# Streaming the moving columns of six projection blocks in turn from two token halves, in pieces of 64 to 2

## The chip, the cores and the metric

The kernel runs on one core of a Trainium2 chip. The metric is the device time of one execution in microseconds, as the median over runs. All numbers of the trace come from one profiled execution.

## What is computed

The reference is four blocks in a row on one sequence of 256 tokens with 2048 features, all in float32: a state space mixer, a sparse latent attention mixer, a gated MLP and a stick-breaking attention. Only the first one is touched here, and of it only its input projection:

```python
def ssd_mixer(x, w_in, conv_w, conv_b, dt_bias, a_log, d_skip, norm_g, w_out):
    b, L, _ = x.shape
    proj = x @ w_in
    z, xbc, dt = jnp.split(proj, [SSD_D_INNER, SSD_D_INNER + SSD_CONV_DIM], -1)
    xbc = jax.nn.silu(causal_depthwise_conv(xbc, conv_w, conv_b))
    ...
    return yg.astype(x.dtype) @ w_out
```

Here x is 256 x 2048, SSD_D_INNER is 4096, and w_in has 4096 columns for z, 4096 for the x part of xbc, 2048 for its B and C parts and 64 for dt.

## The kernel before

Every large product is made from operands split in two: a float32 value is rounded to a head of type float32r, and the rest (value less head) is kept as a second float32r tile. A product is then three matmuls: head by head, head by rest, rest by head. TensorE adds the three, over all parts of the contraction, in G, four PSUM banks of 512 float32 columns.

The weights come in units of 128 x 1024 float32 (512 KB). SyncE fetches a unit into one of four RAW buffers, ScalarE casts it into the head half of a slot (line 1074), VectorE subtracts and writes the rest half (line 1502), and TensorE uses it. The slots are W0, W1, W2 and, while the first mixer runs, WY24 and WY28, which lie in the tile YY (the profile drops the numbers: W and WY). The class `Plan` lists units, blocks and slots; `unit` in each engine's program walks the list, and small tasks (convolution, decay, gating and so on) are started between units.

A block is 512 columns of the projection: 8 units, each with two of the 16 contraction parts. `("x", g)` and `("z", g)` for g from 0 to 7 alternate. The names at line 768 are: `X`, the tile AA, with the turned input as [128, 16 parts, head and rest, 256 tokens]; `h` and `l`, the 128 x 128 head and rest of the weights, which are loaded (LDWEIGHTS); `o`, 256 columns of a G bank. The moving operand is the 256 tokens of one part, contiguous, 1024 bytes in a partition, and `o` is 256 contiguous float32. A unit has 2 parts x 4 groups of 128 features x 3 = 24 matmuls of 256 columns, a block 192. Line 672 is the helper `mm` that records every matmul (in the changed kernel it is line 679).

The order of the work on TensorE is that of the list of units with the small tasks of the state space part between them: transposes of XG (line 685), products of E with XD, a sum over SZ by ones, products of CT and BT. Blocks write the two halves of G in turn, and a block waits until the block before the last has been read out.

The tile addresses are fixed by hand: AA begins 496 bytes past a multiple of 512, the weight slots and YY 128 bytes past one (`LINES`, `STILL`, `MOVING`). In the output projections the roles are turned: the tokens are loaded and the weights stream, in up to 512 columns.

Of the kernel before, what the change touches and what calls it, by code (L numbers as in the profile page):

```python
# [37 lines left out]
class Plan:  # L38
# [97 lines left out]
    def slots(self):  # L136

        first = {b: us[0] for b, us in self.blocks.items()}
        last = {b: us[-1] for b, us in self.blocks.items()}
        extra = {"y1": (first["bc", 1], last["z", 7] + 1), "z1": (first["bc", 1], last["z", 6] + 1),  # L140
                 "y3": (first["ms", 0], last["gate", 7] + 1), "y5": (first["u5", 0], last["z5", 6] + 1),
                 "x7": (first["k7", 0], last["z7", 3] + 1)}
        for i, (j, n) in enumerate(((1, 12), (2, 1), (2, 6), (2, 11), (3, 2))):
            extra[f"a{i}"] = (self.blocks["o1", j][n], first["ms", 0])
            extra[f"b{i}"] = (self.blocks["o2", j][n], first["v5", 1])
        for i in range(2):
            extra[f"c{i}"] = (self.blocks["o4", 3][2 * i], len(self.units))
        free = [(0, None)]
        self.slot, self.prior, self.turn = {}, {}, {}
        self.slot_end, ready = {}, 0  # L150
        for u, t in self.steps:
            if 0 < u < 3:
                free.insert(0, (u, None))
            for name, (a, z) in extra.items():
                if u == a and t != 1:
                    free.append((name, None))
            free = [x for x in free if x[0] not in extra or u < extra[x[0]][1]]
            while ready < len(self.units):
                fit = [x for x in free if str(x[0])[0] not in "ab" or ready < extra[x[0]][1]]
                if not fit:  # L160
                    break
                free.remove(fit[0])
                self.slot[ready], self.prior[ready] = fit[0]
                self.turn.setdefault((u, t), []).append(ready)
                ready += 1
            if t != 0:
                free.append((self.slot[u], u))
                self.slot_end[self.slot[u]] = u


class Signal:
# [23 lines left out]
def program(nc, A, out, at, bank, counting):  # L195
# [25 lines left out]
    def up(s, *event):  # L221
        s.n += 1
        note(s, event)
        return s.sem, 1
# [9 lines left out]
    def on(*event):  # L234
        if counting:
            return unit_done.sem, 1
        name, n = at[event]
        return signals[name].sem, n
# [103 lines left out]
    def pair_of(u):  # L342
        s = plan.slot[u]
        if s in (0, 1, 2):
            w = (W3M if units[u][0][0] in ("o1", "o2", "o3", "o4") else W3)[s]
            return w[:, 0:UW], w[:, UW:2 * UW]
        if s[0] in "abc":
            w = {"a": WA, "b": WB, "c": WC}[s[0]][int(s[1])]
            return w[:, 0:UW], w[:, UW:2 * UW]
        if s == "x7":  # L350
            return W7[:, 0:UW], W7[:, UW:2 * UW]
        k = 24 if s == "z1" else 28
        return WY[k][:, 0:UW], WY[k][:, UW:2 * UW]
# [313 lines left out]
    def tensor_program():  # L667
# [3 lines left out]
        def mm(o, l, r, start, stop):  # L671
            return e.matmul(o, l, r, start=start, stop=stop, skip_group_check=True)  # L672
# [16 lines left out]
        def unit(u, part=None):  # L689
            b, kts, width, _ = units[u]  # L690
            name, i = b
            us = plan.blocks[b]
            if u == us[0] and plan.before[b] and part != 1:
                e.wait_ge(*on("g_read", plan.before[b]))
            if u == 0:
                e.wait_ge(*on("rest", 0, 0))
            elif part != 1:
                e.wait_ge(*on("rest", u))
            wh, wl = pair_of(u)
            half = 2 * plan.half[b]  # L700
            if name == "k":
                if i == 0:
                    e.wait_ge(*on("ck"))
                wh = wh.rearrange("p (h c n) -> p h c n", h=4, c=2)
                wl = wl.rearrange("p (h c n) -> p h c n", h=4, c=2)
                for h in range(4):
                    o = G[:, half + h // 2, (h % 2) * T:(h % 2 + 1) * T]
                    for c in range(2):
                        mm(o, wh[:, h, c, :], CK[:, c, 0, :], c == 0 and h % 2 == 0, False)
                        mm(o, wh[:, h, c, :], CK[:, c, 1, :], False, False)  # L710
                        last = mm(o, wl[:, h, c, :], CK[:, c, 0, :], False, c == 1)
                last.then_inc(*up(unit_done, "unit", u))
                return
            if name == "v":
                wh = wh.rearrange("p (c m) -> p c m", c=2)
                wl = wl.rearrange("p (c m) -> p c m", c=2)
                for t in range(2):
                    o = G[:, half + t, :]
                    for c in range(2):
                        xh, xl = (CK[:, c, q, t * P:(t + 1) * P] for q in range(2))  # L720
                        mm(o, xh, wh[:, c, :], c == 0, False)
                        mm(o, xh, wl[:, c, :], False, False)
                        last = mm(o, xl, wh[:, c, :], False, c == 1)
                last.then_inc(*up(unit_done, "unit", u))
                return
            X = {"q": CQ, "qi": CQ, "o1": YY, "o2": YY, "o3": YY, "o4": YY}.get(name, AA)
            s, i0, k1 = {"v5": (1, 2, 8), "v7": (2, 0, 10)}.get(name, (0, 8, 0))
            copied = i > i0 or (i == i0 and kts[0] < k1)
            if copied:
                e.wait_ge(*on("copied", s, kts[0] // 2))  # L730
                X = AS
            n = len(kts)
            wh = wh[:, 0:n * width].rearrange("p (k n) -> p k n", k=n)
            wl = wl[:, 0:n * width].rearrange("p (k n) -> p k n", k=n)
            nk = units[us[-1]][1][-1] + 1
            for j, k in enumerate(kts):
                if u == 0 and j == 1:
                    e.wait_ge(*on("rest", 0))
                if name == "bc" and i == 0 and k % 2 == 0:
                    e.wait_ge(*on("xt", k))  # L740
                if name in ("q", "qi") and i == 0 and k == 0:
                    e.wait_ge(*on("cq"))
                if name in ("o1", "o2", "o3", "o4") and i < 2 and k % 4 == 0:
                    e.wait_ge(*on(name + "_in", k // 4))
                if b in (("cq", 0), ("v5", 0)) and k % 4 == 0:
                    e.wait_ge(*on("at1" if name == "cq" else "at2", k // 4, 1 if part is None else part))
                if b == ("q7", 0) and P * k in [c for c, _ in LAST_COLS]:
                    e.wait_ge(*on("at3", k))
                if name in TOKENS:
                    step = 256 if name in ("o1", "o2", "o3", "o4") else 512  # L750
                    cols = range(0, width, step)
                    for t in range(2) if part is None else (part,):
                        xh, xl = (X[:, k, q, t * P:(t + 1) * P] for q in range(2))
                        for x, w in ((xh, wh), (xh, wl), (xl, wh)):
                            for c in cols:
                                last = mm(G[:, half + t, c:c + min(step, width)], x, w[:, j, c:c + min(step, width)],
                                          k == 0 and c == 0 and x is xh and w is wh, k == nk - 1 and x is xl)
                else:
                    for f in range(width // P):
                        o = G[:, half + f // 2, (f % 2) * T:(f % 2 + 1) * T]  # L760
                        h, l = wh[:, j, f * P:(f + 1) * P], wl[:, j, f * P:(f + 1) * P]
                        mm(o, h, X[:, k, 0, :], k == 0 and f % 2 == 0, False)
                        mm(o, h, X[:, k, 1, :], False, False)
                        last = mm(o, l, X[:, k, 0, :], False, k == nk - 1)
            if part != 0:
                last.then_inc(*up(unit_done, "unit", u))
            elif u == us[HALVED[b][1] - 1]:
                last.then_inc(*up(pe_made, "half", b))
# [1623 lines left out]
```

## Time and profile before

| | us |
|---|---|
| median of 2 runs | 2424.04 |
| the runs | 2423.53 and 2424.55 |
| span of the profiled execution, first to last instruction | 2422.2 |
| TensorE busy in it | 2412.6 |
| VectorE busy | 1571.3 |
| ScalarE busy | 1243.8 |

The profiled execution's own time is known as its span; the runs' median is 1.8 us above it. Busy times overlap between engines. A matmul's duration in the trace covers its whole way through the array, so that durations of neighbours overlap; the pace is read from the starts of stretches.

### The profile page before, as it was taken

How to read it: one execution, taken by the hardware profiler on the slowest of the kernel's cores; microseconds unless marked ns; L12 is line 12 of the kernel's file. 1: busy time of each engine (PE TensorE's matmuls, PEld its weight loads, DVE VectorE, ACT ScalarE, POOL GpSimd, SP SyncE). 2: the span in 40 equal slices, each digit the busy share in tenths (PEclk: the TensorE clock that was granted, in tenths of full speed). 3: DMA queues.
4: the chain of work that ended last, by engine and by line, in shares of the span. 5: the costliest groups of instructions: out<-in, count | busy, mean ns of one | idle time of the engine just before them, and what ended most of it. 6: DMA issues, size and time to landing. Idle time of an engine off the chain costs nothing.

```text
span 2422.2 us, 45365 instructions
## 1 busy us (share of the span) xinstructions
PE 2412.6 (100%) x19584; PEld 2336.7 (96%) x19584; DVE 1571.3 (65%) x2104; ACT 1243.8 (51%) x1427; POOL 88.8 (4%) x68
## 2 busy tenths in 40 slices
PE   9999999999999999999999999999999999999998
PEld 9999999999999999999988899999999999999998
DVE  6778888865577766665575556656655555555556
ACT  5446665654364565554464445445444445455463
POOL 0001000100031000000000000000000000000002
PEclk9999999999999999999999999999999999999999
DMA  8666666657755655547657666666655576655645
GB/s 258 197 194 185 207 189 186 187 182 246 235 164 165 192 166 149 161 152 243 222 193 240 196 198 194 194 185 196 182 188 190 188 239 204 184 173 173 192 157 183
DMA packets 265048, 467.90 MB, mean 193 GB/s; under 512 B 18512, under 2 KB 68240, under 8 KB 262928
## 3 DMA queue, kind: packets, MB, share of 16 engines
q1 hardware_dynamic: 264704, 464.74, 61.9%
q8 instruction: 154, 2.52, 0.4%
q14 instruction: 46, 0.38, 0.0%
q10 hardware_dynamic: 144, 0.26, 0.0%
HBM read 452.16 MB, written 4.26 MB: 188 GB/s over the span
## 4 chain that ended last, share of the span: by engine, by line
PE 98%; DVE 1%; DMA 1%; ACT 0%; issue 0%; ACTq 0%
PE G L672 91%; PE M L672 5%; PE M L685 1%; DMA RAW<-in_ssd_w_in 1%; DVE W2m L1502 0%; DVE W0m L1502 0%; DVE E L1585 0%; ACT W0m L1074 0%; DVE E L1626 0%; DVE SZ L1656 0%; DVE E L1587 0%; DVE W L1498 0%; ACT L1154 0%; DVE W L1502 0%; DVE W1m L1502 0%
## 5 line engine op out<-in xcount | busy, mean ns | idle before, releaser
L672 PE MATMUL G<-AA,W 128*128 128x256 f32 x7908 | 936.7, 277 | 0.6 <-DVE AA L1506 0.4
L672 PEld LDWEIGHTS G<-AA,W 128*128 128x128 f32 x7908 | 914.7, 188 | 5.6 <-issue 3.5
L1502 DVE TENSOR_TENSOR W<-RAW,W 128x1024 fp32r<-128x1024 f32 (+1 forms) x445 | 556.0, 1252 | 361.1 <-ACT W L1074 359.9
L1074 ACT CAST W<-RAW 128x1024 fp32r<-128x1024 f32 (+1 forms) x445 | 463.7, 1047 | 457.1 <-PE G L672 447.7
L672 PE MATMUL G<-AA,WY 128*128 128x256 f32 x2508 | 304.2, 277 | 0.0
L672 PEld LDWEIGHTS G<-AA,WY 128*128 128x128 f32 x2508 | 293.0, 188 | 1.7 <-issue 1.2
L1502 DVE TENSOR_TENSOR WY<-RAW,WY 128x1024 fp32r<-128x1024 f32 (+1 forms) x112 | 140.9, 1260 | 73.8 <-ACT WY L1074 73.8
L672 PE MATMUL G<-W0m,YY 128*128 128x256 f32 x1512 | 183.7, 276 | 0.4 <-DVE W0m L1502 0.2
L672 PE MATMUL G<-W1m,YY 128*128 128x256 f32 x1512 | 183.1, 276 | 0.1
L672 PE MATMUL G<-W,YY 128*128 128x512 f32 x792 | 181.3, 389 | 0.0
L672 PE MATMUL G<-W2m,YY 128*128 128x256 f32 x1488 | 180.4, 276 | 0.0
L672 PEld LDWEIGHTS G<-W,YY 128*128 128x128 f32 x792 | 148.4, 188 | 30.7
L672 PEld LDWEIGHTS G<-W0m,YY 128*128 128x128 f32 x1512 | 176.9, 188 | 1.0 <-DVE W0m L1502 0.8
L672 PEld LDWEIGHTS G<-W1m,YY 128*128 128x128 f32 x1512 | 176.6, 188 | 0.8 <-DVE W1m L1502 0.6
L672 PEld LDWEIGHTS G<-W2m,YY 128*128 128x128 f32 x1488 | 174.0, 188 | 0.2
L1074 ACT CAST WY<-RAW 128x1024 fp32r<-128x1024 f32 (+1 forms) x112 | 116.2, 1043 | 100.2 <-PE G L672 98.6
L1502 DVE TENSOR_TENSOR W1m<-RAW,W1m 128x1024 fp32r<-128x1024 f32 x63 | 78.5, 1246 | 77.0 <-ACT W1m L1074 76.9
L1502 DVE TENSOR_TENSOR W2m<-RAW,W2m 128x1024 fp32r<-128x1024 f32 x62 | 76.9, 1240 | 68.9 <-ACT W2m L1074 68.6
L1502 DVE TENSOR_TENSOR W0m<-RAW,W0m 128x1024 fp32r<-128x1024 f32 x63 | 78.2, 1241 | 65.3 <-ACT W0m L1074 65.1
L1074 ACT CAST W1m<-RAW 128x1024 fp32r<-128x1024 f32 x63 | 66.2, 1050 | 82.6 <-PE G L672 78.7
L1074 ACT CAST W0m<-RAW 128x1024 fp32r<-128x1024 f32 x63 | 66.2, 1051 | 80.9 <-PE G L672 80.8
L1074 ACT CAST W2m<-RAW 128x1024 fp32r<-128x1024 f32 x62 | 65.2, 1052 | 80.2 <-PE G L672 78.5
(301 smaller groups left out, 2387.4 us busy)
## 6 DMA issues: line engine op xcount, KB each, us to landing
RAW<-in_a_w_in SPq DMA_DIRECT2D x192, 512.0 KB, 4.0
RAW<-in_ssd_w_in SPq DMA_DIRECT2D x160, 512.0 KB, 4.4
RAW<-in_b_w_in SPq DMA_DIRECT2D x128, 512.0 KB, 4.0
RAW<-in_dsa_w_in SPq DMA_DIRECT2D x72, 512.0 KB, 3.6
RAW<-in_ssd_w_out SPq DMA_DIRECT2D x64, 512.0 KB, 4.8
RAW<-in_dsa_w_out SPq DMA_DIRECT2D x64, 512.0 KB, 4.1
RAW<-in_a_w_out SPq DMA_DIRECT2D x64, 512.0 KB, 3.7
RAW<-in_b_w_out SPq DMA_DIRECT2D x32, 512.0 KB, 3.7
```

Of the source, the lines that this page charges most:

```text
L672: return e.matmul(o, l, r, start=start, stop=stop, skip_group_check=True)
L685: return e.transpose(o, i, idn)
L1074: e.copy(wh[:, 0:n], RAW[:, v % NR, 0:n]).then_inc(*up(cast_done, "cast", v))
L1502: e.tensor_tensor(wl[:, 0:n], RAW[:, v % NR, 0:n], wh[:, 0:n].bitcast(F), ALU.subtract).then_inc(*up(rest_done, "rest", v))
```

## The change

Two things are added and three operands are put through one of them. `ORDERS` gives six blocks a piece length: 64 for x of group 2, 32 for z of group 2, 16 and 8 for x and z of group 3, 4 and 2 for x and z of group 4. `turned` views 256 contiguous columns as two halves of 128 and walks them in pieces: n columns of the first half, n of the second, the next n of the first, and so on. The moving operand and the result are walked alike, so each token's result lands where it did before. Blocks that are not in the table keep their contiguous walk.

```diff
+ORDERS = {("x", 2): 64, ("z", 2): 32, ("x", 3): 16, ("z", 3): 8, ("x", 4): 4, ("z", 4): 2}
+
+
+def turned(ap, n):
+    return ap.rearrange("p (a b c) -> p b a c", a=2, c=n) if n else ap
...
                     for f in range(width // P):
                         o = G[:, half + f // 2, (f % 2) * T:(f % 2 + 1) * T]
                         h, l = wh[:, j, f * P:(f + 1) * P], wl[:, j, f * P:(f + 1) * P]
-                        mm(o, h, X[:, k, 0, :], k == 0 and f % 2 == 0, False)
-                        mm(o, h, X[:, k, 1, :], False, False)
-                        last = mm(o, l, X[:, k, 0, :], False, k == nk - 1)
+                        o, xh, xl = (turned(a, ORDERS.get(b, 0)) for a in (o, X[:, k, 0, :], X[:, k, 1, :]))
+                        mm(o, h, xh, k == 0 and f % 2 == 0, False)
+                        mm(o, h, xl, False, False)
+                        last = mm(o, l, xh, False, k == nk - 1)
```

All engines have the same instructions in the same order as before. What differs is the form of 1152 matmuls. On TensorE, where the block x of group 2 ends and z of group 2 begins, there stands in the kernel before (WY_72 and WY_71 are the slots WY28 and WY24, E and XD belong to the state space part):

```order
109 L672 MATMUL M<-E_80,XD 64x256
110 L672 MATMUL M<-E_80,XD 64x128
111 L672 MATMUL G<-AA,WY_72 128x256 x24
112 L672 MATMUL G<-AA,WY_71 128x256 x24
113 L672 MATMUL M<-E_80,XD 64x256
```

and in the changed one, at the same place on TensorE:

```order
109 L679 MATMUL M<-E_80,XD 64x256
110 L679 MATMUL M<-E_80,XD 64x128
111 L679 MATMUL G<-AA,WY_72 128x2x2x64 x24
112 L679 MATMUL G<-AA,WY_71 128x4x2x32 x24
113 L679 MATMUL M<-E_80,XD 64x256
```

Nothing moved; the 256 columns became 2 x 2 x 64 in the last unit of one block and 4 x 2 x 32 in the first of the next.

## Rows read from the trace of the kernel before

**Rows 1.** The page: TensorE's busy time, and its granted clock in 40 slices.
```profile
PE 2412.6 (100%) x19584; PEld 2336.7 (96%) x19584; DVE 1571.3 (65%) x2104; ACT 1243.8 (51%) x1427; POOL 88.8 (4%) x68
...
PEclk9999999999999999999999999999999999999999
```

**Rows 2.** The page: the chain that ended last, by engine and by line.
```profile
PE 98%; DVE 1%; DMA 1%; ACT 0%; issue 0%; ACTq 0%
PE G L672 91%; PE M L672 5%; PE M L685 1%; DMA RAW<-in_ssd_w_in 1%; DVE W2m L1502 0%; DVE W0m L1502 0%; DVE E L1585 0%; ACT W0m L1074 0%; DVE E L1626 0%; DVE SZ L1656 0%; DVE E L1587 0%; DVE W L1498 0%; ACT L1154 0%; DVE W L1502 0%; DVE W1m L1502 0%
```

**Rows 3.** Busy time by stretch: blocks z1, x2, z2, x3, z3, x4, z4, x5.
```profile
core 0: us, PE busy (x) PEld busy (x) DVE busy (x) ACT busy (x) POOL busy (x), PEclk, DMA share, GB/s
170.89:195.57 24.68, 24.68 (x216) 24.10 (x215) 21.51 (x31) 13.35 (x13) 5.55 (x3) 1.00 0.70 209
195.57:220.03 24.46, 24.46 (x218) 23.99 (x217) 18.03 (x32) 16.58 (x15) 0.00 (x0) 1.00 0.54 161
220.03:244.72 24.69, 24.69 (x217) 24.11 (x215) 23.25 (x33) 13.25 (x13) 5.55 (x3) 1.00 0.68 196
244.72:269.18 24.46, 24.46 (x219) 23.99 (x217) 18.03 (x32) 16.58 (x15) 0.00 (x0) 1.00 0.57 189
269.18:293.87 24.69, 24.69 (x217) 24.11 (x216) 23.26 (x33) 13.26 (x13) 5.54 (x3) 1.00 0.71 209
293.87:318.33 24.46, 24.46 (x219) 23.99 (x218) 17.97 (x32) 16.58 (x15) 0.00 (x0) 1.00 0.58 177
318.33:343.01 24.68, 24.68 (x216) 24.10 (x215) 23.38 (x34) 13.21 (x13) 5.55 (x3) 1.00 0.67 195
343.01:367.47 24.46, 24.46 (x218) 23.99 (x217) 17.69 (x31) 16.57 (x15) 0.00 (x0) 1.00 0.58 191
```

**Rows 4.** Timeline of TensorE in blocks bc2 and bc3, with nothing between.
```profile
start us, us, engine line op out<-in xcount [idle before <-releaser]
...
64.11 8.32 PE L672 MATMUL G<-AA,W 128*128 128x256 f32 x72
72.27 5.60 PE L672 MATMUL G<-AA,WY 128*128 128x256 f32 x48
77.71 8.32 PE L672 MATMUL G<-AA,W 128*128 128x256 f32 x72
```

**Rows 5.** Timeline of TensorE in the last attention: streams of 384 and 128 columns.
```profile
2031.00 0.33 PE L672 MATMUL M<-SPH,TGR 128*128 128x384 f32 x1
2031.17 0.34 PE L672 MATMUL M<-SPL,TGR 128*128 128x384 f32 x1
2031.35 0.22 PE L672 MATMUL M<-SPH,ONR 128*128 128x128 f32 x1
2031.40 0.28 PE L672 MATMUL M<-SPL,ONR 128*128 128x128 f32 x1
```

**Rows 6.** Timeline of TensorE: 512 columns of W, loaded operand from YY or AA.
```profile
1274.17 11.09 PE L672 MATMUL G<-W,YY 128*128 128x512 f32 x48
1285.10 11.36 PE L672 MATMUL G<-W,AA 128*128 128x512 f32 x48
1296.29 33.97 PE L672 MATMUL G<-W,YY 128*128 128x512 f32 x149
```

**Rows 7.** Timeline of TensorE in the second mixer: plain float32 products.
```profile
835.81 0.81 PE L672 MATMUL M<-PT,VVB 128*128 128x256 f32 x4
836.46 0.82 PE L672 MATMUL M<-SC,VVB 128*128 128x256 f32 x4
```

**Rows 8.** Groups by line in the six blocks' stretch: busy us, mean ns, idle before.
```profile
L672 PE MATMUL G<-AA,W 128*128 128x256 f32 x698 | 83.8, 278 | 0.0
L672 PE MATMUL G<-AA,WY 128*128 128x256 f32 x456 | 54.6, 277 | 0.0
L1502 DVE TENSOR_TENSOR W<-RAW,W 128x1024 fp32r<-128x1024 f32 x30 | 39.8, 1333 | 14.8 <-ACT W L1074 14.8
L1074 ACT CAST W<-RAW 128x1024 fp32r<-128x1024 f32 x30 | 30.8, 1046 | 23.2 <-PE G L672 23.0
...
L1626 DVE TENSOR_TENSOR E<-E,CB 128x1536 f32<-128x1536 f32 x6 | 10.5, 1751 | 0.0
...
L1618 DVE TENSOR_TENSOR XD<-M,dtT 128x512 f32<-128x512 f32 x6 | 4.1, 684 | 0.0
```

**Rows 9.** Timeline of TensorE in blocks x2 and z2, around the state space part.
```profile
215.66 1.57 PE L672 MATMUL M<-E,XD 128*64 128x256 f32 x16
217.16 5.75 PE L672 MATMUL G<-AA,WY 128*128 128x256 f32 x48
222.84 1.57 PE L672 MATMUL M<-E,XD 128*64 128x256 f32 x16
```

## The prediction

> **What bounds the kernel now.** I read the page's shares first: TensorE is busy 2412.6 us of a 2422.2 us span, and the granted clock stands at 9 (90% or more of full speed) in all 40 slices [rows 1]. Then the chain of waits: 98% of it is TensorE, 91% the matmuls of line 672 that write G [rows 2]. So what a matmul in G gains or loses comes out at the end one for one, and what the other engines do is cover. The median of the runs shown is 2424.04 us, the profiled execution's span 2422.2; I take the 1.8 us between them as lying around the span, and count differences from 2424.0.
>
> Next, the stretches of the table of windows that hold the six blocks, and the block on either side. They last 24.46 us for an x block and 24.69 (24.68 the last) for a z block, at clock 1.00, the 2.4 GHz level [rows 3]. Six of them make 3 x 24.46 + 2 x 24.69 + 24.68 = 147.44 us. In each of them stand 192 matmuls of 256 columns and some small ones of the state space part.
>
> What one such matmul takes is read from starts, not from durations (a duration of 275 ns overlaps the next two). Where nothing else runs on TensorE, 72 matmuls take 72.27 - 64.11 = 8.16 us and 48 take 77.71 - 72.27 = 5.44 us: 113.33 ns each, both from W and from WY [rows 4]. The clock alone would give 256 / 2.4 = 106.67 ns; the measured pace is that times 17/16. Is the sixteenth a price of a matmul or of a column? The matmuls on SPH and SPL answer: 384 columns go in 2031.17 - 2031.00 = 0.17 us, 128 columns in 2031.40 - 2031.35 = 0.05 [rows 5], and 512 columns in (1285.10 - 1274.17) / 48 = 227.7 ns [rows 6]. By 0.443 ns a column these would be 0.170, 0.057 and 226.7. So the loss goes with the columns, 6.67 ns in 256, and not with the number of matmuls. All of these operands are contiguous.
>
> **The change part by part.** Nothing is added, removed or moved: the same 1152 matmuls (6 blocks of 8 units of 24) stand in the same places, with the same waits, weights and results at the same addresses; only the sequence of columns inside a matmul differs, on the moving side and in G alike. At the measured pace they are 1152 x 113.33 = 130.6 us. What can change is the time of a column, and the hand-overs to other matmuls.
>
> *The pace.* The trace of before has no matmul whose columns come in pieces, so I bound it. From below: the whole sixteenth is lost somewhere on the way of the columns, and if another sequence avoided it, 1152 x 6.67 = 7.7 us would go. From above, by the nearest rows: four matmuls on PT and VVB (two of 256 columns and two of 128, 768 in all) take 836.46 - 835.81 = 0.65 us, or 0.85 ns a column, about twice the 0.443 [rows 7]; a stream at half pace exists here. If all six blocks ran at it, 1152 x 113.3 = 130.6 us would be added. Between these ends the size of a piece matters. A piece costs nothing as long as it holds at least as many columns as are fetched or written together; call that number U. Below it the time of a matmul is 113.3 x U / n, where n is the piece. The six sizes then add, at 192 x 113.33 = 21.76 us a block: nothing for U up to 2; 21.8 for U = 4 (the block of 2 alone doubles); 21.8 x (1 + 3) = 87 for U = 8; 21.8 x (1 + 3 + 7) = 239 for U = 16. A second form is a fixed price p for each jump from one half to the other: 256/n pieces for n = 64, 32, 16, 8, 4, 2 are 252 in a set of six, 246 more than now, times 192 matmuls is 47,232 jumps, so 0.42 ns (one column's time at 2.4 GHz) would be 20 us, and 1.03 ns is where 2% (48.5 us, about what a measurement of this kernel can tell from no change) is reached.
>
> I take zero. Reasons: the pace does not depend on where a stream lies or how long it is [rows 4, 5]; and on VectorE, the nearest rows with an operand that jumps back, E with CB (384 columns read four times) takes 1751 ns for 1536 columns and XD 684 for 512, so 1024 columns more cost 1067 ns, 1.04 a column, with the jumps in it [rows 8]. That is another engine, hence weak.
>
> The Trainium skill bears on just this, and speaks on both sides. Its "Advanced Engine Details and Errata", section Memory Cachelines, says of PSUM that lines are 8 bytes and that "Any non-contiguous AP significantly slows down matmuls", but also that it is pairs of neighbours that should be contiguous; of SBUF that lines are 16 bytes and two hits on one are enough. By the pairs the sum stays at 2424, since the smallest piece is two neighbours of four bytes; by the blunt sentence all six blocks would be slower, which is rival 4. No row here shows a matmul in pieces, so neither is borne out.
>
> *The phase against the weights.* Where the loaded operand lies can move the pace a little: with the weights from YY 512 columns take 227.7 ns, from AA (1296.29 - 1285.10) / 48 = 233.1 [rows 6]. The changed walk meets the weight load otherwise. At 5.4 ns a matmul either way that is 1152 x 5.4 = 6.2 us. I take none.
>
> *Hand-overs.* Behind the small matmuls the pace is slower for a while: the 48 matmuls from 217.16 to 222.84 take 118.3 ns each, that is 0.24 us over [rows 9]. There are six such places in a pair of blocks (two of XG, two of E with XD, one of SZ, one of CT), 18 in all, so at 0.24 us some 4.3 us hang on this catching up, and I leave them as they are.
>
> *Cover.* ScalarE's casts wait for G's matmuls to free a slot (23.0 us of waiting for W in the window), and VectorE waits for the casts (14.8) [rows 8]; both run ahead, so a slower TensorE makes nobody else late and a gain of 6% in a unit of 2.72 us stays inside what they have left. TensorE's own idle time before G's matmuls is 0.0 us in the window, so no wait for weights lies there to be lengthened.
>
> The sum is 2424.0 + 0 = 2424.0 us.
>
> **The rivals.**
> 1. Pairs are too small (U = 4): only the block in pieces of 2 is slower, from 113 to 227 ns a matmul, or every jump costs up to 1 ns. Time 2424 + 21.8 = 2446; the second form gives up to 2472. For it: the stream shows no spare, it already runs a sixteenth under the clock. Against: a half-pace stream is seen only where each column is passed slowly from the start.
> 2. Slower: columns are fetched in groups of 16 (U = 16), for which the sixteenth lost per column speaks: one time of 17 for each 16 columns, 7.08 ns a group. A piece of 8, 4 or 2 then fetches a whole group each time: 227, 453 and 907 ns a matmul in z3, x4 and z4. Time 2424 + 239 = 2663. Groups of 8 give 2424 + 87 = 2511. It decides for over 2% from U = 8. Against it: a loss per group says nothing of how much of a group must be used.
> 3. The sixteenth disappears: 106.67 ns, time 2416. For it: both halves lie 512 bytes apart and the order of addresses is new. Against: no row that differs in address, tile or length runs under 113.3.
> 4. Any jump slows a matmul to half pace whatever the piece, also at 64: 2424 + 130.6 = 2555. It is the mechanism that the skill's sentence on PSUM above would have; the half-pace row [rows 7] has contiguous operands, so it only gives the price.
> That the change does not do what it says is excluded: the forms of the instructions have the pieces in them.
>
> **How the numbers follow.** Forecast 0.54; rival 1 0.24; rival 2 0.15; rival 3 0.04; rival 4 0.03. The forecast's own range is 2417 to 2431 (phase and hand-overs, 6.2 to 7 us). The range for 8 in 10 takes in rival 3's end and rival 1 with both forms: 2416 to 2475; only rivals 2 and 4 lie outside, 0.18. Faster by over 2% would need 48.5 us of a possible 7.7: 0.01. Slower by over 2%: rivals 2 and 4, 0.18. Within 2%: the other 0.81.
>
> **What would show it.** The starts in the six stretches: at 113.3 ns in undisturbed stretches, and each block 24.5 to 24.7 us as the blocks of x5 and z5 beside them. Durations stay at 275 ns. Rival 1 shows z4 alone at 46 us; rival 2 shows z3, x4 and z4 at rising lengths (46, 90 and 177 us); rival 3 shows blocks of 23.2; rival 4 all six at 46. The forecast is wrong if any stretch of 24 matmuls has a pace off 113 by more than 6 ns, or if the time leaves 2417 to 2431.

## The result: 2440.85 us, a ratio of 1.0069

The changed kernel takes 2440.85 us (2440.72 to 2440.98, 2 runs) against 2424.04: 1.0069 times the time before, with a 95% interval of 1.0052 to 1.0085, 16.8 us more. That is within the 2% named in the prediction and clear of noise. The forecast was no change.

The page of the profile after, its head and the chain by engine, beside [rows 1, 2]:

```profile
span 2439.7 us, 45365 instructions
...
PE 2429.1 (100%) x19584; PEld 2352.8 (96%) x19584; DVE 1571.3 (64%) x2104; ACT 1244.6 (51%) x1427; POOL 87.1 (4%) x68
...
PE 95%; DVE 2%; DMA 1%; ACT 1%; issue 1%; POOL 0%; SPq 0%; ACTq 0%; POOLq 0%
```

Only TensorE is busy longer, by 16.5 us, and the span is longer by 17.5; the busy times of the other engines are within 2 us of what they were. Busy time by stretch after, the blocks z1, x2, z2, x3, z3, x4, z4 and x5, which answer to [rows 3]:

```profile
170.99:195.68 24.69, 24.69 (x216) 24.11 (x215) 21.52 (x31) 13.37 (x13) 5.55 (x3) 1.00 0.70 210
195.68:220.14 24.46, 24.46 (x218) 23.99 (x217) 18.03 (x32) 16.57 (x15) 0.00 (x0) 1.00 0.54 160
220.14:245.97 25.83, 25.83 (x217) 25.24 (x215) 23.50 (x34) 13.26 (x13) 5.51 (x3) 1.00 0.69 206
245.97:271.65 25.68, 25.68 (x219) 25.20 (x218) 19.07 (x32) 16.56 (x15) 0.00 (x0) 1.00 0.56 178
271.65:298.31 26.66, 26.66 (x217) 26.06 (x215) 22.08 (x33) 13.38 (x13) 5.49 (x3) 1.00 0.70 215
298.31:325.20 26.89, 26.89 (x218) 26.39 (x217) 20.01 (x33) 16.76 (x15) 0.00 (x0) 1.00 0.50 143
325.20:360.03 34.83, 34.83 (x216) 34.15 (x215) 21.91 (x34) 13.56 (x13) 4.39 (x3) 1.00 0.56 170
360.03:384.55 24.52, 24.52 (x218) 24.05 (x217) 16.74 (x28) 16.49 (x15) 0.00 (x0) 1.00 0.45 127
```

The first column behind the stretch is its length. Against the same blocks before, x2 (pieces of 64) is longer by 0.00 us, z2 (32) by 1.14, x3 (16) by 1.22, z3 (8) by 1.97, x4 (4) by 2.43 and z4 (2) by 10.15, together 16.91; x5, contiguous again, by 0.06. Divided by 192 matmuls these are 0, 6, 6, 10, 13 and 53 ns each. The granted clock is 1.00 in all of them. In what follows "a block is longer" means against 24.46 us for an x block and 24.69 for a z block, and per matmul means that difference divided by 192.

Starts show it as well, in the timeline of TensorE after, in z3 (pieces of 8) and z4 (pieces of 2):

```profile
282.29 6.14 PE L679 MATMUL G<-AA,WY 128*128 128x256 f32 x48
288.26 3.15 PE L679 MATMUL G<-AA,W 128*128 128x256 f32 x24
...
334.92 8.22 PE L679 MATMUL G<-AA,WY 128*128 128x256 f32 x48
342.97 8.21 PE L679 MATMUL G<-AA,W 128*128 128x256 f32 x48
```

48 matmuls take 5.97 us in z3 (124 ns each) and 8.05 us in z4 (168 ns), where [rows 4] show 113.33.

### The profile page after: what moved, and what is told of

It reads as the page before. It is cut to its first block, busy times and chain, and to the rows that moved or that the text cites. A ratio compares the mean times of both kernels' runs of the same rounds, so it can differ in the third digit from the quotient of the medians.

```text
span 2439.7 us, 45365 instructions
## 1 busy us (share of the span) xinstructions
PE 2429.1 (100%) x19584; PEld 2352.8 (96%) x19584; DVE 1571.3 (64%) x2104; ACT 1244.6 (51%) x1427; POOL 87.1 (4%) x68
## 4 chain that ended last, share of the span: by engine, by line
PE 95%; DVE 2%; DMA 1%; ACT 1%; issue 1%; POOL 0%; SPq 0%; ACTq 0%; POOLq 0%
PE G L679 89%; PE M L679 5%; PE M L692 1%; DMA CSB<-cs_scratch 1%; DMA RAW<-in_ssd_w_in 1%; DVE W L1510 0%; ACT W L1082 0%; DVE W1m L1510 0%; DVE E L1593 0%; DVE E L1634 0%; DVE E L1595 0%; POOL YT L2290 0%; DVE TT L2220 0%; DVE WY L1510 0%; DVE W0m L1510 0%
## 5 line engine op out<-in xcount | busy, mean ns | idle before, releaser
L679 PE MATMUL G<-AA,W 128*128 128x256 f32 x7908 | 946.8, 278 | 1.2 <-DVE W L1510 0.7
L679 PEld LDWEIGHTS G<-AA,W 128*128 128x128 f32 x7908 | 924.3, 188 | 6.2 <-issue 3.5
L679 PE MATMUL G<-AA,WY 128*128 128x256 f32 x2508 | 311.1, 281 | 0.0
L679 PEld LDWEIGHTS G<-AA,WY 128*128 128x128 f32 x2508 | 299.6, 188 | 1.7 <-issue 1.2
```

## The experiments

Each looks at one profiled run, mostly at its blocks x2 to z4. The standard is the contiguous block of the kernel before, 24.46 and 24.69 us, unless another is named.

**Which side.** One run walks only the moving operand in pieces, one only G.

```diff
-                        o, xh, xl = (turned(a, ORDERS.get(b, 0)) for a in (o, X[:, k, 0, :], X[:, k, 1, :]))
+                        xh, xl = (turned(a, ORDERS.get(b, 0)) for a in (X[:, k, 0, :], X[:, k, 1, :]))
```


> Only the moving operand is walked in pieces; G is written contiguously, so the tokens of the six blocks land in another order (the computation is changed there). After the change the six blocks lost, against 113.3 ns a matmul: 0 at 64, 7 at 32, 7 at 16, 12 at 8, 14 at 4, 53 at 2. Theory READ (the loss is on the side that fetches the moving columns): the same six losses come back, time 2441. Rival WRITE (it is on the side that adds into G): all six blocks at 113.3 to 114, time 2424. Rival BOTH (the steps of 7 to 14 ns come from the reads, the 53 ns at pieces of 2 from the writes): the steps stay for 32 to 4, the block of 2 falls to about 127 ns, time 2433.

```diff
-                        o, xh, xl = (turned(a, ORDERS.get(b, 0)) for a in (o, X[:, k, 0, :], X[:, k, 1, :]))
+                        o, xh, xl = turned(o, ORDERS.get(b, 0)), X[:, k, 0, :], X[:, k, 1, :]
```


> Only G is walked in pieces, the moving operand is read contiguously (tokens of the six blocks land in another order, the computation is changed there). READ: six blocks at 113.3, time 2424. WRITE: 113, 121, 120, 125, 127, 167 ns again, time 2441. BOTH: 113.3 for 64 to 4, and 150 to 167 ns at pieces of 2, time 2431 to 2434.

The moving side alone: 2440.48 us. G alone: 2423.63, where the kernel before on the same chip took 2423.78. Stretches z2, x4 and z4 of the first:

```profile
219.97:245.80 25.83, 25.83 (x217) 25.24 (x215) 23.51 (x34) 13.24 (x13) 5.51 (x3) 1.00 0.70 204
...
298.14:325.04 26.90, 26.90 (x219) 26.41 (x218) 20.02 (x33) 16.79 (x15) 0.00 (x0) 1.00 0.50 141
325.04:359.86 34.82, 34.82 (x216) 34.14 (x215) 21.92 (x34) 13.55 (x13) 4.38 (x3) 1.00 0.55 170
```

and z2, x4 and z4 of the second:

```profile
220.20:244.89 24.69, 24.69 (x217) 24.11 (x215) 23.25 (x33) 13.25 (x13) 5.55 (x3) 1.00 0.68 196
...
294.04:318.50 24.46, 24.46 (x219) 23.99 (x218) 18.02 (x32) 16.58 (x15) 0.00 (x0) 1.00 0.57 181
318.50:343.18 24.68, 24.68 (x216) 24.11 (x215) 23.24 (x33) 13.26 (x13) 5.55 (x3) 1.00 0.69 204
```

READ holds to 0.01 us in each block, and G in pieces of 64 to 2 costs nothing (smaller pieces of G were not tried). So the whole loss lies on the side where the moving columns are read.

**Size or place of the block.** The six sizes in the opposite order.

```diff
+ORDERS = {("x", 2): 2, ("z", 2): 4, ("x", 3): 8, ("z", 3): 16, ("x", 4): 32, ("z", 4): 64}
```


> The six sizes in the opposite order of blocks: 2, 4, 8, 16, 32, 64 in x2, z2, x3, z3, x4, z4. If the size of the piece sets the pace: 167, 127, 125, 120, 121, 113 ns, time 2441 again. Rival (the place sets it: x against z blocks, weight slots, or a disturbance that grows from block to block): x2 stays near 113 and z4 stays slowest whatever the size, or the steps change by over 4 ns.

2440.63 us. The blocks are longer by 53, 13, 10, 6, 6 and 0 ns a matmul in x2 to z4 (34.64, 27.13, 26.46, 25.91, 25.62 and 24.72 us): the size sets it.

**All blocks in pieces of 64**, both sides.

```diff
+ORDERS = {(c, g): 64 for g in range(8) for c in "xz"}
```


> All 16 blocks x and z in pieces of 64, both sides as in the change; the reference's result. If pieces of 64 are free, as x2 says: 2424, the ratio to before within 0.2% of 1, all blocks at 113.3 ns. Rival (x2 was free by its place): up to 16 x 1.2 = 19 us more, 2443. A gain below 113.3 would be a surprise to both.

2423.74 us, ratio 1.000 (0.9991 to 1.0010), blocks of 24.46 and 24.69 us. Pieces of 64, turned between these two places, are free, and bring nothing.

**Is it a meeting with the weight load?** Four runs. First AA moved by 256 bytes, then to a multiple of 512, then the weights moved along with it:

```diff
-    AA = place("AA", [P, 16, 2, T], R, line=MOVING)
+    AA = place("AA", [P, 16, 2, T], R, line=240)
```


> AA begins 240 instead of 496 bytes past a multiple of 512, nothing else. Theory PHASE (the steps of 7 to 14 ns come from reads of the moving columns that meet reads of the weights at the same place modulo 512): the contiguous AA blocks change their pace as well (up to 120 ns, 5 to 40 us in all), and the steps at 32 to 4 change by 3 ns or more, up or down. Rival PIECE (a jump costs by itself): contiguous blocks stay at 113.3, the ladder stays 113, 121, 120, 125, 127, 167 within 2 ns, time 2441.

```diff
-    AA = place("AA", [P, 16, 2, T], R, line=MOVING)
+    AA = place("AA", [P, 16, 2, T], R, line=0)
```


> AA begins at a multiple of 512 bytes instead of 496 past one, so that pieces of 64, 32 and 16 columns begin at multiples of 64 bytes; nothing else. Theory LINE (columns are read in lines of some tens of bytes, and a piece costs by the lines that it touches; now each piece of 16 and 32 straddles one more than it needs): z2 and x3 fall from 120-122 to 113-116 ns, z3 (pieces of 8) falls by 3 ns or more, z4 stays at 167; time 2436 to 2438. Rival JUMP (each step to the other half costs, wherever it begins): the ladder stays 113, 121, 120, 125, 127, 167 within 2 ns, time 2441.

```diff
-STILL, MOVING = 128, 496
+STILL, MOVING = 144, 496
...
-    AA = place("AA", [P, 16, 2, T], R, line=MOVING)
+    AA = place("AA", [P, 16, 2, T], R, line=0)
```


> AA at 0 as in the run that lost 68 us, and now also the weight slots and YY 16 bytes on (144 past a multiple of 512 in place of 128), so that the distance between moving columns and weights is that of the kernel before again. Theory DISTANCE (what counts is where the moving reads are against the weight reads): contiguous blocks return to 113.3 ns, x2 too, the ladder stays 121, 120, 124, 127, 167; time 2441, apart from products with other tiles. Rival ALIGNMENT (the beginning of AA by itself costs): contiguous blocks stay at 118 to 119, time about 2490.

At 240 the kernel takes 2440.59 us, contiguous blocks stay at 113.3 ns and the six blocks at the lengths that they had, so PIECE holds and PHASE does not. At 0 the kernel takes 2492.35, and with the weights moved too 2531.51. The timeline of TensorE with AA at 0, a contiguous block:

```profile
65.96 8.70 PE L679 MATMUL G<-AA,W 128*128 128x256 f32 x72
74.50 5.86 PE L679 MATMUL G<-AA,WY 128*128 128x256 f32 x48
```

72 contiguous matmuls take 8.54 us, 118.6 ns each, in place of 113.3; with the weights moved as well 8.64 us, 120.0 ns. The stretches of that run with AA at 0 are z1 (contiguous), z2 (pieces of 32), x3 (16) and x5 (contiguous):

```profile
177.40:203.13 25.73, 25.73 (x216) 25.14 (x215) 20.81 (x31) 13.33 (x13) 5.52 (x3) 1.00 0.70 214
...
228.48:254.32 25.84, 25.84 (x216) 25.25 (x215) 22.59 (x34) 13.33 (x13) 5.51 (x3) 1.00 0.68 204
254.32:280.02 25.70, 25.70 (x218) 25.21 (x217) 19.07 (x32) 16.55 (x15) 0.00 (x0) 1.00 0.55 169
...
369.24:394.61 25.37, 25.37 (x218) 24.89 (x217) 17.59 (x29) 16.56 (x15) 0.00 (x0) 1.00 0.45 137
```

Blocks z2 and x3 are as long as with AA at 496 (25.83 and 25.68 us), but the contiguous blocks have come up to them. Against its contiguous neighbours z2 is longer by 0.11 us and x3 by 0.33, 1 and 2 ns a matmul in place of 6; z3, x4 and z4 (26.46, 27.39 and 35.37 us) lose 4, 11 and 50 ns. So LINE and JUMP both missed this run, and the loss of pieces of 32 and 16 does not add to that of AA at 0: it shows only where a contiguous walk runs at 113.3 ns. Whether the two have one cause was not shown. DISTANCE is refuted, since restoring the distance restored nothing. ALIGNMENT has the pace of the contiguous blocks about right but not the time (about 2490): the first output projection begins at 523.05 us of that run, against 522.50 with AA alone moved, so the further 39 us lie behind the first projection and were not followed. Why 496 and 240 are good places and 0 is not was not settled.

The fourth halves the loads for a given number of columns: 512 columns for each load of weights.

```diff
+LONG = {("x", 2): 256, ("z", 2): 32, ("x", 3): 16, ("z", 3): 8, ("x", 4): 4, ("z", 4): 2}
+def woven(ap, n):
+    return bass.AP(ap.tensor, ap.offset, [list(ap.ap[0]), [n, 256 // n], [256, 2], [1, n]])
...
+                            mm(G[:, half + f // 2, :], h, x, k == 0 and f % 2 == 0, False)
+                            last = mm(G[:, half + f // 2, :], l, x, False, k == nk - 1)
```


> The six blocks stream 512 columns for each load of weights: head and rest of a part (1024 bytes apart) in turn, in pieces of 256 (contiguous), 32, 16, 8, 4 and 2, with 128 matmuls of 512 columns a block in place of 192 of 256 (they compute something else). In 256 columns a load, pieces of 32, 16, 8, 4 and 2 lost 7, 7, 11, 14 and 54 ns. Theory READS (the loss is a matter of the moving reads alone): it doubles in 512 columns, from 226.7 to 240, 240, 249, 254 and 333 ns. Rival LOADS (the loss comes from reads of the moving columns that meet those of a weight load): it stays about the same for each load, 227 to 234 ns for 32 and 16 and about 240 for 4; pieces of 2 in between at 280 to 300. Contiguous: 226.7 in both, or 233 as with the weights in AA.

The contiguous x2 takes 31.74 us for 128 matmuls, and a z block would take 0.23 us more, as elsewhere. Against that z2 (pieces of 32, 32.93 us) is longer by 1.0 us, x3 (16, 33.30) by 1.6, z3 (8, 33.95) by 2.0, x4 (4, 34.19) by 2.5 and z4 (2, 44.80) by 12.8: 7, 12, 15, 19 and 100 ns a matmul of 512 columns. In 256 columns these were 6, 6, 10, 13 and 53. READS asks for twice the loss for a load, LOADS for the same; measured is 1.3 to 1.9 times, near READS for pieces of 16 and 2, near LOADS for 32, between them for 8 and 4. So the loss grows with the columns read and is not set by the loads alone; that a part of it hangs on the loads is not excluded. The distance between the pieces is 1024 bytes here, but that is not what differs: pieces of 16, 4 and 2 at 1024 bytes lose 6, 13 and 53 ns in the next runs.

**Jumps or places.** Pieces of 4, 2 and 16 with other distances between the two pieces:

```diff
+WOVEN = {("x", 2): (4, 64), ("z", 2): (4, 112), ("x", 3): (4, 124), ("z", 3): (4, 132), ("x", 4): (4, 144), ("z", 4): (4, 256)}
+def woven(ap, n, d):
+    return bass.AP(ap.tensor, ap.offset, [list(ap.ap[0]), [n, P // n], [d, 2], [1, n]])
...
+                            xh = xl = woven(xh, *WOVEN[b])
```


> All six blocks in pieces of 4 columns on the moving side alone, with the second half not 128 columns (512 bytes) behind the first, but 64, 112, 124, 132, 144 and 256 in x2, z2, x3, z3, x4, z4 (the head is read in place of the rest too, some columns twice and some not at all, so the six blocks compute something else; G is written contiguously). Theory PLACE (the cost comes from two places a round distance apart): distances off a multiple of 64 columns (112, 124, 132, 144) run at 113 to 116 ns, 64 and 256 at 127 or more; time about 2429. Rival JUMP: all six at 125 to 129 ns, time 2424 + 1152 x 13.5 ns = 2440.

> As the one with pieces of 4, in pieces of 2 columns and distances 64, 112, 126, 130, 136 and 256. PLACE: 126 and 130 (and perhaps 112 and 136) at 113 to 130 ns, 64 and 256 at 167; time 2424 + 2 x 10.3 + up to 14. JUMP: all six near 167 ns, time 2424 + 1152 x 53.5 ns = 2486. LINE sits between: 126 and 130 put both pieces of a pair into lines with other offsets, at most 10 ns of difference.

> As the one with pieces of 4, in pieces of 16 columns and distances 64, 112, 120, 136, 144 and 256. PLACE: 64 and 256 at 120 ns, the others at 113 to 116; time 2426 to 2429. JUMP: all six at 120 ns, time 2424 + 1152 x 6.7 ns = 2432. LINE: multiples of 16 columns (64, 112, 144, 256) at 120, while 120 and 136 differ, since there the two pieces of a pair begin 32 bytes apart within a line.

Pieces of 4: 2436.46 us, a matmul longer by 13, 8, 9, 14, 7 and 13 ns. Pieces of 2: 2483.38, longer by 50 to 53 ns at every distance. Pieces of 16: 2431.52, longer by 6 ns, 10 at 136 columns. PLACE holds nowhere. JUMP holds for pieces of 2, and for pieces of 16 but for the 136, where LINE set 120 and 136 apart and only 136 is; at pieces of 4 the distance matters by up to 7 ns, which neither PLACE nor JUMP has.

**Odd places**, and single columns:

```diff
+WOVEN = {("x", 2): (1, 128), ("z", 2): (2, 127), ("x", 3): (4, 130), ("z", 3): (4, 129), ("x", 4): (8, 130), ("z", 4): (16, 130)}
```


> Moving side alone in pieces, the head read in place of the rest (the six blocks compute something else): x2 pieces of 1 at distance 128, z2 pieces of 2 at 127, x3 pieces of 4 at 130, z3 pieces of 4 at 129, x4 pieces of 8 at 130, z4 pieces of 16 at 130. Theory JUMP (a price for each jump, whatever the place): 2 at 127 keeps 165 to 169 ns, 4 at 130 and 129 keep 121 to 129, 8 keeps 124 to 126, 16 keeps 120; pieces of 1 take twice those of 2, about 330 ns, or 220 at half pace if what limits is a read of one piece every 1.3 ns and more. Rival LINES OF 16 BYTES (the half of the pieces that now crosses a multiple of 16 bytes needs two reads): 2 at 127 rises to 200 ns or more, 4 at 130 and 129 to 145 or more, 8 and 16 rise by 3 ns or less. Time 2424 + 40 + 10 + 6 = 2480 for JUMP.

2462.88 us. The six stretches:

```profile
195.80:219.81 24.01, 24.01 (x218) 23.54 (x217) 17.59 (x31) 16.60 (x15) 0.00 (x0) 1.00 0.54 161
219.81:254.62 34.81, 34.81 (x216) 34.13 (x215) 25.30 (x37) 13.53 (x13) 4.38 (x3) 1.00 0.60 185
254.62:289.81 35.19, 35.19 (x218) 34.55 (x217) 19.93 (x31) 16.90 (x15) 0.00 (x0) 1.00 0.43 124
289.81:324.32 34.51, 34.51 (x215) 33.83 (x215) 21.54 (x32) 13.52 (x13) 4.38 (x3) 1.00 0.49 149
324.32:354.82 30.50, 30.50 (x218) 29.95 (x217) 19.75 (x31) 16.77 (x15) 0.00 (x0) 1.00 0.47 136
354.82:382.31 27.49, 27.49 (x217) 26.89 (x216) 20.77 (x31) 13.32 (x13) 5.50 (x3) 1.00 0.59 188
```

Both theories fall. Pieces of 4 that no longer begin at multiples of 16 bytes (130, 129) lose 56 and 51 ns in place of 13, pieces of 8 lose 31 and of 16 lose 15: crossing a multiple of 16 bytes costs much, more than LINES allowed for 8 and 16, while pieces of 2 at 127 stay at 53. And single columns, each a jump of 512 bytes, are *faster* than a contiguous walk: 24.01 us, against 24.46.

**Short jumps and even steps.**

```diff
+def gapped(ap, n):
+    return bass.AP(ap.tensor, ap.offset, [list(ap.ap[0]), [2 * n, P // n], [n + 4, 2], [1, n]])
...
+                            xh = xl = gapped(xh, ORDERS[b])
```


> The ladder of the change on the moving side alone (head read for rest too, some columns read twice, so the six blocks compute something else), but the second piece lies only 4 columns (16 bytes) behind the end of the first. Theory BREAK (the end of a contiguous run costs, wherever the next one begins): 113, 121, 120, 124, 121 to 128, 164 to 168 ns in x2, z2, x3, z3, x4, z4, time 2440. Rival DISTANCE (only far jumps cost, near ones are read on): 113 to 116 ns for 64 to 4, at most 140 for 2, time 2425 to 2430.

```diff
+STEPS = {("x", 2): 2, ("z", 2): 4, ("x", 3): 8, ("z", 3): 16, ("x", 4): 64, ("z", 4): 128}
+def stepped(ap, s):
+    return ap.rearrange("p (a s) -> p s a", s=s) if s else ap
```


> The moving side alone, column by column with an even step of 2, 4, 8, 16, 64 and 128 columns (8 to 512 bytes) in x2, z2, x3, z3, x4, z4; G contiguous (tokens of the six blocks land in another order, the computation is changed there). Theory RUN (only walks that are made of contiguous runs pay, for each break; single columns are read one by one): all six at 111.7 ns, time 2424 - 2 = 2422. Rival PLACE (a change of the 16 bytes costs): 2 at 113 to 120, 4 and more at 160 ns or above, time 2424 + 5 x 9 = 2470.

Short jumps: 2427.13 us; 64 and 32 lose 5 and 6 ns, 16 and 8 lose 3 and 1, pieces of 4 *gain* 2, pieces of 2 lose 7. BREAK falls; DISTANCE has the time and the pieces of 16 to 2, but not the loss of 64 and 32. (In pieces of 4 this walk reads each second piece again as the first of the next pair.) Even steps: 2512.98 us; steps of 2, 4, 8 and 16 columns lose 113, 119, 104 and 106 ns (half pace), 64 loses 26, and 128, which is the single columns again, gains 2. RUN falls, and PLACE, which asked for 160 ns or more from a step of 4 on and at most 120 for the step of 2, misses the steps of 2, 64 and 128.

**Two readers.** A picture that fits much of this: columns are taken two at a time, the first of each two by one reader, the second by another, and a reader pays when its next column lies in another 16 bytes (4 columns). It is an inference from the runs above; one more run puts it to the test.

```diff
+WALKS = {("x", 2): [[4, 64], [1, 2], [2, 2]], ("z", 2): [[8, 32], [1, 4], [4, 2]],
+         ("x", 3): [[32, 8], [1, 16], [16, 2]], ("z", 3): [[1, 128], [130, 2]],
+         ("x", 4): [[16, 16], [1, 4], [4, 4]], ("z", 4): [[128, 2], [1, 64], [64, 2]]}
+def walked(ap, w):
+    return bass.AP(ap.tensor, ap.offset, [list(ap.ap[0])] + w)
```


> Six other walks on the moving side alone (head read for rest too, so the six blocks compute something else). x2: of each 4 columns 0, 2, 1, 3. z2: of each 8 columns 0, 4, 1, 5, 2, 6, 3, 7. x3: of each 32 columns 0, 16, 1, 17 and so on. z3: single columns of two places 130 apart. x4: of each 16 columns 0, 4, 8, 12, 1, 5 and so on. z4: of each 128 columns 0, 64, 1, 65 and so on. Theory TWO READERS (every second column goes to the same reader, and a change of its 16 bytes costs): changes in a reader are 64, 32, 32, 32, 128, 32, so 113 to 127 ns in x2, 111.7 in z2, x3, z3 and z4, and 140 or more in x4; time about 2424 - 2 + 6 = 2428. Rival FAR HALVES (only two places 512 bytes apart are fast): z2, x3, z3 and z4 at 140 to 230 ns, time 2424 + 4 x 5 to 4 x 22 us. Rival STEP (an inner step other than one column is read at half pace, two columns in the inner loop excepted): x2, z2, x3, z3, z4 at 111.7 and x4 at about 220.

2426.18 us. Its six stretches:

```profile
195.73:220.19 24.46, 24.46 (x219) 23.99 (x217) 18.02 (x32) 16.59 (x15) 0.00 (x0) 1.00 0.53 157
220.19:244.41 24.22, 24.22 (x217) 23.65 (x216) 22.96 (x33) 13.12 (x13) 5.47 (x3) 1.00 0.68 196
244.41:268.42 24.01, 24.01 (x219) 23.54 (x218) 17.59 (x31) 16.54 (x15) 0.00 (x0) 1.00 0.59 194
268.42:292.64 24.22, 24.22 (x217) 23.65 (x215) 22.92 (x33) 13.05 (x13) 5.48 (x3) 1.00 0.69 197
292.64:321.15 28.51, 28.51 (x218) 27.99 (x217) 21.77 (x36) 16.74 (x15) 0.00 (x0) 1.00 0.60 191
321.15:345.37 24.22, 24.22 (x216) 23.65 (x215) 20.34 (x29) 13.40 (x13) 5.48 (x3) 1.00 0.64 191
```

x2 is as the contiguous block, z2, x3, z3 and z4 are 0.45 to 0.47 us shorter, x4 is longer by 4.05 us (21 ns a matmul, 134 in all). FAR HALVES and STEP are refuted; TWO READERS has five blocks right and misses x4, where it asked for 140 or more. All walks with AA at 496 beside each other, with the changes that a count over their addresses gives for each reader in 256 columns:

| walk on the moving side | changes in a reader | ns a matmul against contiguous |
|---|---|---|
| single columns from two places; short jumps, pieces of 4 | 32 or 33 | -2 |
| short jumps, pieces of 8, 16, 32, 64 | 49, 57, 61, 63 | 1, 3, 6, 5 |
| short jumps, pieces of 2 | 65 | 7 |
| contiguous; pieces of 64; 0, 2, 1, 3 | 64 | 0 |
| pieces of 32, 16, 8, 4 at 128 | 64 | 6, 6, 10, 13 |
| pieces of 16 and of 4 at other distances | 64 | 6 to 10; 7 to 14 |
| pieces of 16, 8, 4 at 130; 4 at 129 | 72, 80, 96; 64 and 96 | 15, 31, 56, 51 |
| two 16-byte places by turns (step 64; 0, 4, 8, 12) | 128 | 26, 21 |
| pieces of 2 | 128 | 50 to 53 |
| steps of 2, 4, 8, 16 | 128 | 104 to 119 |

The count tells the coarse groups apart (32 or 33 changes are the fastest walks, 72 and more lose at least 15 ns), but it is not a price: between 57 and 65 changes the loss runs from 0 to 14 ns, with AA at 0 the contiguous walk has the same 64 changes and loses 5, and within 128 the walks in which a reader soon comes back to a place lose less. The readers themselves are inferred and not shown; what the runs show is the table.

**A faster version.** AA is stored so that token 2b + a lies at column 128a + b during the first projection, and its units read single columns of the two halves in turn.

```diff
+def halves(ap):
+    return ap.rearrange("p k (a b) -> p k a b", a=2)
+def parted(ap):
+    return ap.rearrange("p k (b a) -> p k a b", a=2)
+def paired(ap):
+    return ap.rearrange("p (a b) -> p b a", a=2)
...
+                        if name in ("bc", "dt", "x", "z"):
+                            xh, xl = paired(xh), paired(xl)
...
-                head(AA[:, k:k + 2, 0, :], XS[:, k:k + 2, :], "xt_h", k)
+                head(halves(AA[:, k:k + 2, 0, :]), parted(XS[:, k:k + 2, :]), "xt_h", k)
...
```


> The kernel before, with AA stored so that token 2b + a stands at column 128a + b while the first projection runs, and its 80 units (bc, dt, x, z) reading the moving operand as column b of the first half, then of the second, for all b; G is written contiguously and the reference's result is kept. If a walk of single columns takes 111.7 ns, as the x2 block of the odd places did: 3888 matmuls x 1.6 ns = 6.2 us less, 2417.5, ratio 0.9974; all undisturbed stretches of bc2, bc3 and x0 at 111.7 ns. Rival (that block did not read what it names, or was fast for another reason): 113.3 or more, time 2424 or higher, or another result than the reference's.

2421.52 us, ratio 0.9989 (0.9980 to 0.9998): faster than both kernels, by 2.7 us where 6.2 was expected. The pace is as expected, by the timeline of TensorE:

```profile
63.39 8.20 PE L684 MATMUL G<-AA,W 128*128 128x256 f32 x72
71.43 5.52 PE L684 MATMUL G<-AA,WY 128*128 128x256 f32 x48
76.79 8.20 PE L684 MATMUL G<-AA,W 128*128 128x256 f32 x72
```

8.04 us for 72, 111.7 ns each. What is missing is in the waits of TensorE up to 540 us of that run, the first two of which the kernel before doesn't have:

```profile
PE M L684 <- POOL SZ L2303: 2.9, 4, 1.2
PE G L684 <- DVE W1m L1517: 2.2, 1, 2.2
...
PE G L684 <- DVE W L1517: 0.9, 1, 0.9
```

The faster TensorE comes to the gating's sum before GpSimd has its input, and to the first output projection before VectorE has its weights: 5.1 us of new waits. That is more than the 3.5 us missing because the blocks gain more than expected: an undisturbed x block takes 24.01 us and a z block 24.22, 0.45 and 0.47 less, where 192 x 1.6 ns are 0.31.

The same with AA at a multiple of 512, where contiguous blocks lost 5.3 ns:

> As the column by column kernel, with AA at a multiple of 512 bytes, where contiguous blocks took 118 to 119 ns. Theory RUN: single columns do not meet what slowed the runs there: 111.7 ns in bc2, bc3 and x0, and of the 68 us that AA at 0 cost, the part of the first projection (3888 x 5.4 ns = 21 us) and 6 more are gone: 2492 - 27 = 2465. Rival (the loss at 0 is one of every walk): 117 ns or more, time 2485 to 2492.

2458.80 us, and 72 matmuls take 8.04 us there too: RUN holds for the pace. The 2492.35 us of that place belong to a kernel with six blocks in pieces, and these are 12.8 us longer there than contiguous ones. An estimate for contiguous blocks with AA at 0 is therefore 2479.5, about 21 us above the single columns; that kernel was not run. The single columns are free of what the place of AA costs a contiguous walk.

## Why the prediction was wrong, point by point

- *What bounds the kernel*: right. All six blocks' 16.9 us reached the end, and the span grew by 17.5; most of the rest is a wait of 0.5 us for weights (W1m) in the first output projection, whose cause was not followed.
- *The pace, "I take zero"*: this is the step that failed. It rested on U = 2, pieces free as long as they hold two neighbours. Measured are 6, 6, 10, 13 and 53 ns a matmul for pieces of 32, 16, 8, 4 and 2 on the moving side, 16.9 us in all. Both signs that the prediction named came: stretches more than 6 ns off 113, and a time outside 2417 to 2431. That 2440.85 lies in the range for 8 in 10 is owed to the share given to rival 1.
- *The two forms of a price*: neither fits. With a unit U, pieces of U columns and more are free and pieces of half U double the time; the measured loss begins at 32 and reaches 47% at 2. With a fixed price p, the 16.9 us over 47,232 jumps are 0.36 ns each, near the 0.42 tried there, but by size it is 0 ns for 64, 0.8 for 32, 0.4 for 16, 0.3 for 8, 0.2 for 4 and 0.4 for 2.
- *The evidence for zero*: that the contiguous pace is the same in rows 4 and 5 said nothing of walks with jumps, and VectorE's rows, called weak, did not carry over. Nor is the contiguous pace independent of where a stream lies: the prediction's own reading of rows 6 has 227.7 against 233.1 ns, and with AA at 0 contiguous blocks run at 118.6.
- *What a measurement can tell*: 2% was put too high; the change of 0.7% stands clear of its interval.
- *The bound from above*, half pace, held for the six blocks (the worst, z4, is at 1.47 times), though not for every walk: a step of 4 columns runs at 233 ns, 2.06 times. *The bound from below*, 106.67 ns, was not met; the best walk found runs at 111.7.
- *G's side*: the sum took both sides as one. The run with G alone shows its share: 0.
- *The phase against the weights*, taken as none: moving AA by 256 bytes changed nothing, and restoring its distance to the weights did not restore the pace. With half the loads the loss for a load grew 1.3 to 1.9 times, so a part that goes with the loads stays possible.
- *Hand-overs* and *cover*: right for x2 and for the neighbours, which are unchanged to 0.1 us; the slower blocks were not taken apart for hand-overs.
- *Rival 1* came nearest in time (2446), by a wrong road: z4's matmuls were to double alone; they grew by 47%, and the four blocks before it brought the other 6.8 us. *Rival 2* and *rival 4* did not occur. Rival 4 took the sentence of the Trainium skill ("Advanced Engine Details and Errata", Memory Cachelines) that any non-contiguous pattern in PSUM slows matmuls significantly; in the form tried here, G in pieces of 64 to 2 columns 512 bytes apart, the run with G alone shows 0.0 us in every block; no piece of it was smaller than two neighbours, so the pairs of the same section were not put to the test. The same section's 16-byte lines of SBUF agree with the crooked pieces, which lose 15 to 56 ns; that two hits on a line are enough does not: pieces of 2 and steps of 2 both hit each line twice in a row, and ran at 1.47 and 2 times.
- *Rival 3*: the sixteenth lost does not vanish in this change, but a quarter of it does with single columns.

That the loss lies in the walk of the moving operand is shown. The mechanism behind it, the price of pieces of 32 to 4 above all, and why AA at 0 slows a contiguous walk, stay open.

## What to carry to other kernels

A matmul bound stream pays for how its moving operand is walked, even where every column is read once. Of the walks tried, the contiguous one and pieces of 64 from two places 512 bytes apart ran at the same pace, and single columns from two places in turn ran slightly faster, at both places of AA that were tried. Pieces of 64 are not free everywhere: with the second piece 16 bytes behind the first they lost 5 ns a matmul. Writing the result in pieces of 64 to 2 columns was free, so a permutation in such pieces is better put there, or into the writing of the operand. Before trusting a contiguous pace as the best there is, compare it with the clock's (113.3 against 106.7 ns here): the rest can hang on the walk and on the tile's address. And a price measured against the contiguous pace holds for that address: with AA at 0 pieces of 32 cost 1 ns in place of 6, because the contiguous walk was slower.

## What was not expected of the hardware

- Single float32r columns from two places run at 111.7 ns for 256, below the 113.3 of a contiguous walk, at distances of 4, 16, 64, 128 and 130 columns alike.
- A step of two columns is as slow as one of sixteen: 227 and 220 ns for 256 columns.
- The address of the moving tile changes a contiguous pace by 5 ns (118.6 against 113.3 ns; 120.0 where the weights moved by 16 bytes as well) with nothing else running on TensorE.
- Blocks in pieces of 32 and 16 columns last as long with AA at 0 as with AA at 496 (25.84 and 25.70 against 25.83 and 25.68 us), while the contiguous blocks grow by 0.9 to 1.0 us.
